# Two transformer blocks on one core: shorter chains in the first block, and an output projection that begins with six tiles of heads

## Chip, cores and metric

The kernel runs on one core of a Trainium2 chip. The metric is device time in microseconds (us), the median of the runs. A profile is one more execution, taken by the hardware profiler; its times count from the start of its span.

## What is computed

Two blocks on 512 tokens of width 1024, all in fp32. The first: an RMS norm, three branches (retention, neighbourhood attention, attention to 256 memory tokens) with gates, an output projection, and a mixture of experts with 16 experts in 4 groups, two experts a token. The second: two layers, each with three kinds of attention whose heads are concatenated, projected and normed, then a gated feed-forward network (FFN). Cut to the lines that matter here:

```python
mem_n = _rmsnorm(mem, g_mem)                  # used by the third branch only
grp_p = softmax(t @ w_rg + b_rg); exp_logits = t @ w_re + b_re     # router: 4 + 16 columns
x = _rmsnorm(x, g_final)                      # end of block 1 ("norm_first")
h = _rms(x, g_attn_pre[l]) * (1.0 + sc_a) + sh_a    # start of block 2
# heads of layer l: 4 mla, 8 gqa, 8 half heads of diff; layer 0 also for 256 context tokens
d = od[:, :, 0] - lam * od[:, :, 1]
d = _rms(d, g_diff_sub) * (1.0 - lam_init)
y = concatenate([y_mla, y_diff, y_gqa]) @ w_out[l]
x = x + gt_a * _rms(y, g_attn_post[l])
```

## The kernel before

Everything is feature-major: a tensor of 1024 features is 8 tiles (KT) of 128 partitions by 512 tokens (SEQ), or by 768 (ALL) with the 256 tokens of memory or context behind them (CTX). SyncE (SP) streams the weights in chunks of 1 MB (16 blocks of 128x128) through a ring of 3; a chunk is loaded when the one three before it has been released. Each engine has its program in order; semaphores join them. `begin()` is a barrier on the signals of TensorE (pe), ScalarE (act) and VectorE (dve), `begin(wait=False)` only counts the stage.

**Block 1, the stages in order on TensorE.** norm_x: ScalarE squares eight tiles (L443), TensorE sums all eight with a matrix of ones (`sums`, L420), ScalarE takes the root (L451), VectorE the reciprocal (L469) and the scaled tiles (L519). A second form of the same norm exists for other stages: `post_square` (L487) on ScalarE, `post_add` (L496) on VectorE, which adds up squares 0 to 6, and `post_sums` (L502, L504) with two matmuls. ret_qk (L675, L646) is 8 tiles from 4 chunks. Then norm_mem of the 256 memory tokens, a tiny lambda matmul (L2005), ret_v0 and ret_v1 (`values_pe`, L730), two chunks each, of which a token tile needs both. Rope and the branches follow. GpSimd (pool) loads ctxT behind norm_mem. After the branches: norm_moe; the router's logits, 32 matmuls with a 128x128 tile of h as weights and 20 moving columns (L2078); 32 transposes of h into h_tok (L2089), which ScalarE copies (L2318, behind two exponentials of the router) and GpSimd stores to DRAM; on VectorE a chain of some 60 small operations that choose experts. In its middle TensorE counts the choices ("places", L2095 and L2098, 14 matmuls), near its end it gathers slots (L2103). "unit experts" (L2617, after L2613 and L2616) is what SyncE waits for before it loads the first expert's chunks; "rows" (L2642) is what GpSimd waits for before it gathers the first token rows (L1928), and TensorE needs those (L2109). A loop over 23 units follows. At the end of the experts: eight squares, TensorE's L2191 (weighted sums of the first norm of block 2 folded with norm_first) and L2195 (plain sums for norm_first), ScalarE's roots L2374 and L2378, then its shifts (L2359), VectorE's reciprocal and scaled tiles (L2692). in2 (L675) starts with the first shifted tile.

**Block 2, one layer.** in2, values and norms, lifts and rope, then the heads, then out2, then the FFN. Heads (`heads_pe`, `heads_act`, `heads_dve`, `heads_pool`) are pipelined over n = 0 to 19: TensorE makes head n's turned scores (L1183) and products with the values (L1197) while it scores head n + 1 (L1162, L1170) for VectorE's maxima (L1265). ScalarE's order for a head: 8 exponentials (6 in layer 1; L1250) with the rounding of head n + 2's operands between them (L1095, L1109), the shifts of head n + 1 (L1222, L1225), the raw copy (L1237). GpSimd: the low parts of head n + 2 (L1139), then the weighing of head n - 1 (L1304) with the reciprocal that VectorE made (L1276). SyncE copies the next operands when a low part is done.

Matmuls of out2 and the FFN are split: a weight half-chunk w and an activation a are each a rounded part (fp32r, "high") and the rest ("low"), and three products w_high a_high, w_high a_low, w_low a_high are summed (`split_products`, L1642, L1643, L1644). ScalarE makes w_high (`high_part`, L1782), GpSimd w_low (`low_parts`, L1968), three places for them. out2 has m = 0 to 7 output tiles, one half-chunk each, k = 0 to 7 tiles of heads: 0, 1 of mla, 2, 3 of diff, 4 to 7 of gqa. Their high parts are ScalarE's (`out2_high_act`, L1718) and their low parts VectorE's (`out2_low_dve`, L1724). Between heads and out2: four barriers, the difference of the diff heads (L2741, VectorE), its norm (L443, L420, L451, L469, L519). In layer 0 a tile has two pieces of 512 and 256 columns, in layer 1 one of 512.

## Time and profile before

| what | us |
|---|---|
| median of 3 runs (3648.83 to 3658.9) | 3657.96 |
| the profiled execution's own time | 3652.61 |
| its span, first to last instruction | 3650.7 |
| TensorE matmuls busy | 3383.9 (93%) |
| VectorE, ScalarE, GpSimd busy | 1362.9, 888.3, 660.9 |
| mean granted TensorE clock | 0.962 of full |

In a timeline row: start, duration of the merged group, engine, line, operation, out<-in, how many, and in brackets the engine's idle time before it and what ended that. A duration of overlapping instructions reaches from the first start to the last end. An fp32 matmul shows as two instructions, a split one as three. The granted clock is 1.00 at 2.4 GHz and 0.50 at 1.2 GHz.

### The profile page before, as it was taken

What the parts mean: (1) busy time and instruction counts of PE and PEld (TensorE: products, weight loads), DVE (VectorE), ACT (ScalarE), POOL (GpSimd) and SP (SyncE); (2) the same over time, 40 slices, a digit from 0 to 9 for tenths busy, and PEclk for the clock granted to TensorE, in tenths of its full rate; (3) what the DMA queues carried; (4) which work ended last, traced back from release to release, by engine and by line L of the source; (5) the groups of instructions that cost most, each with busy time, mean ns of one, the idle gap of its engine ahead of it and who ended that gap; (6) DMA issues with size and microseconds to landing.
All of it is one profiled execution on the core that took longest, in us unless ns stands there. A gap on an engine that the chain in (4) does not pass through costs nothing. (4 is left out here: it accounts for less than half of the span.)

```text
span 3650.7 us, 33525 instructions
## 1 busy us (share of the span) xinstructions
PE 3383.9 (93%) x12414; PEld 2117.5 (58%) x12414; DVE 1362.9 (37%) x1961; ACT 888.3 (24%) x1558; POOL 660.9 (18%) x406
## 2 busy tenths in 40 slices
PE   7899999999899999899999789999989999789997
PEld 3344454444444444455665568888874666458886
DVE  2246348283201010407567561111142556741113
ACT  2020031110101010203356442222221245532222
POOL 0100020000000000101224222222210023334442
PEclk9999999999799999899999899999999999899999
DMA  4114315351688888411111001111111101112221
GB/s 156 57 46 184 138 35 200 123 197 70 228 321 329 320 324 317 150 46 35 22 29 46 35 35 58 69 68 58 59 45 70 42 16 38 34 65 96 92 92 58
DMA packets 68407, 402.15 MB, mean 110 GB/s; under 512 B 8736, under 2 KB 10144, under 8 KB 26320
## 3 DMA queue, kind: packets, MB, share of 16 engines
q1 hardware_dynamic: 58752, 364.16, 28.3%
q0 software_dynamic: 9552, 36.64, 2.7%
q8 instruction: 62, 1.02, 0.1%
q14 instruction: 41, 0.34, 0.0%
HBM read 369.04 MB, written 16.25 MB: 106 GB/s over the span
## 5 line engine op out<-in xcount | busy, mean ns | idle before, releaser
L1643 PE MATMUL ps<-arena_round 128*128 128x512 f32 (+1 forms) x1584 | 540.9, 354 | 0.0
L1968 POOL TENSOR_TENSOR arena_round<-ring,arena_round 128x1024 fp32r<-128x1024 f32 x148 | 357.2, 2414 | 743.7 <-ACT arena_round L1782 743.7
L646 PE MATMUL ps<-h,ring 128*128 128x512 f32 (+1 forms) x1152 | 429.2, 535 | 4.3 <-DVE mods L805 3.2
L1642 PE MATMUL ps<-h_round,arena_round 128*128 128x512 f32 (+1 forms) x1056 | 378.5, 358 | 13.5 <-DVE arena_round L580 13.3
L2116 PE MATMUL ps<-ring,arena 128*128 128x512 f32 x736 | 331.5, 600 | 13.6 <-DMA ring<-in_stream 11.2
L646 PEld LDWEIGHTS ps<-h,ring 128*128 128x128 f32 x1152 | 219.8, 191 | 213.9 <-issue 205.2
L1644 PE MATMUL ps<-h_round,arena_round 128*128 128x512 f32 (+1 forms) x1056 | 335.2, 359 | 0.0
L1643 PEld LDWEIGHTS ps<-arena_round 128*128 128x128 f32 x1584 | 298.3, 188 | 44.4
L1642 PE MATMUL ps<-arena_round 128*128 128x512 f32 x720 | 258.7, 359 | 21.8 <-DVE h L519 18.3
L1197 PE MATMUL ps<-work,arena 128*128 128x512 f32 (+1 forms) x560 | 269.7, 569 | 5.3 <-ACT work L1250 5.1
L1183 PE MATMUL ps<-arena_round 128*128 128x512 f32 (+2 forms) x504 | 245.7, 561 | 6.3 <-ACT arena_round L1225 6.3
L2116 PEld LDWEIGHTS ps<-ring,arena 128*128 128x128 f32 x736 | 137.4, 191 | 187.8 <-issue 154.6
L1642 PEld LDWEIGHTS ps<-h_round,arena_round 128*128 128x128 f32 x1056 | 198.8, 188 | 61.6 <-issue 13.4
L1265 DVE TENSOR_REDUCE stat<-ps 128x1 f32<-128x768 f32 (+1 forms) x200 | 167.6, 848 | 173.3 <-PE ps L1162 172.6
L1809 DVE TENSOR_TENSOR arena<-work,ps 128x512 f32<-128x512 f32 x66 | 37.9, 597 | 511.4 <-PE ps L1644 508.3
L779 DVE SCALAR_TENSOR_TENSOR work<-ring,arena 128x1024 f32<-128x1024 f32 x192 | 222.9, 1221 | 15.1 <-DMA ring<-in_stream 12.1
L1644 PE MATMUL ps<-arena_round 128*128 128x512 f32 x720 | 218.0, 357 | 0.0
L1782 ACT ACTIVATE arena_round<-ring 128x1024 fp32r<-128x1024 f32 x148 | 156.1, 1055 | 221.1 <-PE ps L1644 213.3
L1250 ACT ACTIVATE work<-ps 128x512 f32<-128x512 f32 (+1 forms) x280 | 157.9, 565 | 200.6 <-PE ps L1183 199.7
L1644 PEld LDWEIGHTS ps<-h_round,arena_round 128*128 128x128 f32 x1056 | 179.8, 188 | 20.1
L758 PE MATMUL ps<-h,ring 128*128 128x512 f32 x384 | 173.4, 603 | 7.8 <-ACT arena L2282 2.9
L1162 PE MATMUL ps<-arena_round 96*128 96x256 f32 (+3 forms) x648 | 162.6, 368 | 11.2 <-DVE work L1592 7.6
(295 smaller groups left out, 4169.0 us busy)
## 6 DMA issues: line engine op xcount, KB each, us to landing
ring<-in_stream SPq DMA_DIRECT2D x324, 1024.0 KB, 4.8
y_rows<-arena POOLq DMA_DIRECT2D x23, 512.0 KB, 7.9
arena<-arena SPq DMA_DIRECT2D x72, 96.0 KB, 2.2
arena<-arena SPq DMA_DIRECT2D x24, 192.0 KB, 3.0
x<-in_xT SPq DMA_DIRECT2D x4, 512.0 KB, 6.5
h_rows<-arena POOLq DMA_DIRECT2D x4, 512.0 KB, 3.6
arena<-in_trig POOLq DMA_DIRECT2D x2, 1024.0 KB, 5.7
arena<-arena SPq DMA_DIRECT2D x16, 128.0 KB, 2.4
```

The costliest lines, as they stand in the source:

```text
L646: mm = pe.matmul(ps[:, banks[pi], 0:cn], w, rhs(k, c0, cn), start=(k == 0), stop=(k == K - 1))
L758: mm = pe.matmul(ps[:, (2 * m + b) % 8, :], w, r(k, 0, SEQ), start=(k == 0), stop=(k == kk - 1))
L779: nc.vector.scalar_tensor_tensor(out=ada_product[:, s, :], in0=ring[:, n % RING, o:o + D], scalar=1.0, in1=c_rows[:, s, :], op0=ALU.mult, ...
L1162: mm = pe.matmul(ps[:, 2 * (u % 2) + c0 // SEQ, 0:cn], q[:, q0:q0 + P], k[:, k0 + c0:k0 + c0 + cn], start=(j == 0), stop=(j == len(product ...
L1183: mm = pe.matmul(ps[:, 4 + g % 2, 0:qn], k[:, t * P:(t + 1) * P], q[:, q0:q0 + qn], start=(i == 0), stop=(i == len(products) - 1))
L1197: mm = pe.matmul(ps[:, head_bank(l, n, part), 0:qn], head_values(n, t), prob[:, g % 4, 0:qn], start=first, stop=last)
L1265: nc.vector.reduce_max(stat[:, g % 8, 0:1], s, AX).then_inc(*maxed.on("heads", l, g))
L1642: pe.matmul(ps[:, banks[pi], 0:cn], wh, high[:, c0:c0 + cn], start=start, stop=False)
L1643: pe.matmul(ps[:, banks[pi], 0:cn], wh, low[:, c0:c0 + cn], start=False, stop=False)
L1644: return [pe.matmul(ps[:, banks[pi], 0:cn], wl, high[:, c0:c0 + cn], start=False, stop=stop) for pi, (c0, cn) in enumerate(pieces)]
L1968: nc.gpsimd.tensor_tensor(w_low[:, s, :], ring[:, c % RING, a:a + HALF * P], w_high[:, s, :].bitcast(F32), ALU.subtract).then_inc(low_spli ...
L2116: mm = pe.matmul(ps[:, bank, :], unit_h[:, k, :], w, start=(k == 0), stop=(k == KT - 1))
```

## The change

- norm_x and norm_mem use the form with VectorE's additions and two matmuls. The order is ret_qk, ret_v0, norm_mem's sums and lambda, ret_v1; VectorE and ScalarE scale the memory after their part of ret_v0; barriers between these stages go. ret_v1 uses banks 4 to 7.
- Router: w_router (20 columns) becomes the weights and h moves, 8 matmuls of 512 columns; ScalarE copies the 20x512 result and four transposes turn it, behind the first group of h_tok. Places: 5 matmuls. The three operations of "unit experts" move behind "units with weights", so they run while TensorE gathers the slots; what SyncE waits for comes after them.
- norm_first: VectorE adds the eight squares, TensorE sums once.
- out2: ScalarE makes the high part of tiles 4 to 7 behind the raw copy of heads 13 to 16 and of tiles 0, 1 behind heads 17, 18, where it also makes the first two weight parts; GpSimd makes the six low parts and two weight parts in the heads, one head later. TensorE takes the six tiles (EARLY) for m = 0 to 2 right behind the heads, with the diff sums (banks 6 and 7) after m = 1's first two, then the two diff tiles (LATE) for m = 0 to 2, then m = 3 to 7 whole. All barriers there go, and weight parts are made three m ahead. The values' buffer is laid out by pair of heads, so that weight parts can overwrite the pairs that are done.

The core of the diff (VectorE's mirrored calls and layout lines left out):

```diff
+        EARLY, LATE = (0, 1, 4, 5, 6, 7), (2, 3)
+        HIGH_AFTER = {MLA_H + GQA_H + 1 + j: 4 + j for j in range(4)}
+        HIGH_AFTER.update({HEADS - 3 + j: j for j in range(2)})
...
+                if n in HIGH_AFTER:
+                    out2_high_act(act, l, [HIGH_AFTER[n]])
+                if HEADS - 3 <= n < HEADS - 1:
+                    high_part(act, OUT2_FIRST[l], n - (HEADS - 3), None, None)
...
+                if HEADS - 2 <= n < HEADS:
+                    q = n - (HEADS - 2)
+                    pool.wait_ge(*before)
+                    low_parts(OUT2_FIRST[l], q, SPLIT_HALVES * l + q, None, 1)
+                    before = low_split, SPLIT_HALVES * l + q + 1
             pool.wait_ge(*before)
...
-        def out2_high_act(l, ks):
+        def out2_low_pool(pool, l, k, before):
+            for _, pi, c0, cn in out2_tiles(l, [k]):
+                pool.wait_ge(*act_moved.at("heads high", l, k, pi))
+                pool.wait_ge(*before)
+                nc.gpsimd.tensor_tensor(h_round[:, k, c0:c0 + cn], h[:, k, c0:c0 + cn],
+                                        heads_high[:, k, c0:c0 + cn].bitcast(F32), ALU.subtract)\
+                    .then_inc(*lowered.on("heads low", l, k, pi))
+                before = lowered.at("heads low", l, k, pi)
+            return before
...
+                if k in LATE:
+                    act.wait_ge(*normed.at(("diff", l), (k - 2) * (2 if with_context(l) else 1) + pi, "end"))
+                else:
+                    act.wait_ge(*weighted.at("heads", l, MLA_H - 1 if k < 2 else MLA_H + GQA_H - 1, "ctx" if pi else "main"))
                 nc.scalar.activation(heads_high[:, k, c0:c0 + cn], h[:, k, c0:c0 + cn], ACT.Copy)\
...
-            for m in range(OUT2_HALVES):
+            def banks(m):
+                return [(m * len(own) + pi) % 8 for pi in range(len(own))]
+            def products(m, ks):
+                for k in ks:
+                    if m == 0:
+                        for pi in range(len(own)):
+                            pe.wait_ge(*(fused if k in LATE else lowered).at("heads low", l, k, pi))
+                    ends_ = split_products(pe, banks(m), split_place(OUT2_FIRST[l], m), k, heads_high[:, k, :], h_round[:, k, :],
+                                           own, k == EARLY[0], k == LATE[-1])
+                if k == LATE[-1]:
+                    for pi, mm in enumerate(ends_):
+                        mm.then_inc(*streamed.on(("out2", l), m, pi))
+            def weights_split(m):
                 pe.wait_ge(low_split, SPLIT_HALVES * l + m + 1)
-                banks = [(m * len(own) + pi) % 8 for pi in range(len(own))]
+            weights_split(0)
+            products(0, EARLY)
+            weights_split(1)
+            products(1, EARLY[:2])
+            for part in ("main", "ctx")[:len(own)]:
+                pe.wait_ge(*act_moved.at("raw", l, HEADS - 1, part))
+            for j in range(len(job_of["diff", l])):
+                sums(pe, ("diff", l), job_of["diff", l], j, 6)
+            products(1, EARLY[2:])
+            weights_split(2)
+            products(2, EARLY)
+            for m in range(3):
+                products(m, LATE)
+            for m in range(3, OUT2_HALVES):
+                weights_split(m)
                 for pi in range(len(own)):
                     if m * len(own) + pi >= 8:
                         pe.wait_ge(*moved_at(("out2", l), m * len(own) + pi - 8))
-                for k in range(KT):
-                    if m == 0:
-                        for pi in range(len(own)):
-                            pe.wait_ge(*fused.at("heads low", l, k, pi))
-                    ends_ = split_products(pe, banks, split_place(OUT2_FIRST[l], m), k, heads_high[:, k, :], h_round[:, k, :], own,
-                                           k == 0, k == KT - 1)
-                for pi, mm in enumerate(ends_):
-                    mm.then_inc(*streamed.on(("out2", l), m, pi))
+                    elif banks(m)[pi] in (6, 7):
+                        for j in range(len(job_of["diff", l])):
+                            pe.wait_ge(*rooted.at(("diff", l), j))
+                products(m, EARLY)
+                products(m, LATE)
             chunks.block += OUT2_HALVES * HALF
         def out2_act(act, l):
...
-                if m + 2 < OUT2_HALVES:
-                    free = streamed.at(("out2", l), m - 1, len(own) - 1) if m else None
-                    high_part(act, OUT2_FIRST[l], m + 2, None, free)
-                else:
-                    high_part(act, FFN_FIRST[l], m + 2 - OUT2_HALVES, None, streamed.at(("out2", l), m - 1, len(own) - 1))
+                free = streamed.at(("out2", l), m, len(own) - 1)
+                if m + 3 < OUT2_HALVES:
+                    high_part(act, OUT2_FIRST[l], m + 3, None, free)
+                elif m < OUT2_HALVES - 1:
+                    high_part(act, FFN_FIRST[l], m + 3 - OUT2_HALVES, None, free)
                 for g, m_, pi, c0, cn in tiles(OUT2_HALVES, pieces_of):
...
-            norm_pe(pe, "norm_x", job_of["norm_x"])
+            post_sums(pe, "norm_x", job_of["norm_x"])
             begin(wait=False)
             run_plain(pe, "pe", "ret_qk", after_norm(pe, "norm_x"))
-            pe.wait_ge(*moved_at("ret_qk", 0))
+            begin(wait=False)
+            for g in (2, 3):
+                pe.wait_ge(*moved_at("ret_qk", g))
+            run_values(pe, "pe", "ret_v0")
+            begin(wait=False)
             pe.wait_ge(inputs_loaded, 16 * 6)
-            norm_pe(pe, "norm_mem", job_of["norm_mem"])
-            begin()
-            pe.wait_ge(*small.at("lambda products"))
-            pe.matmul(ps[:, 7, 0:2 * LAYERS], ones[0:32, :], cols[0:32, 40:40 + 2 * LAYERS], start=True, stop=True)\
...
+                pe.wait_ge(*moved_at("ret_v0", g))
+            post_sums(pe, "norm_mem", job_of["norm_mem"])
+            pe.matmul(ps[:, 1, 0:2 * LAYERS], ones[0:32, :], cols[0:32, 40:40 + 2 * LAYERS], start=True, stop=True)\
                 .then_inc(*multiplied.on("lambda"))
-            run_values(pe, "pe", "ret_v0")
-            begin()
+            for g in (6, 7):
+                pe.wait_ge(*moved_at("ret_qk", g))
             run_values(pe, "pe", "ret_v1")
...
-            for t in range(4):
-                for k in range(KT):
-                    if t == 0:
-                        ready(k, 0)
-                    mm = pe.matmul(ps[:, 0, t * 20:(t + 1) * 20], h[:, k, t * P:(t + 1) * P], w_router[:, k, :],
-                                   start=(k == 0), stop=(k == KT - 1))
-            mm.then_inc(*multiplied.on("logits"))
+            for k in range(KT):
+                ready(k, 0)
+                mm = pe.matmul(ps[0:20, 3, :], w_router[:, k, :], h[:, k, 0:SEQ], start=(k == 0), stop=(k == KT - 1))
+            mm.then_inc(*multiplied.on("turned logits"))
             for t in range(4):
                 for half in range(2):
                     g = 2 * t + half
+                    if g == 1:
+                        pe.wait_ge(*act_moved.at("turned logits"))
+                        for q in range(4):
+                            mm = pe.transpose(ps[:, 0, q * 20:(q + 1) * 20], tmp[0:20, 6, q * P:(q + 1) * P], ident[0:20, 0:20])
+                        mm.then_inc(*multiplied.on("logits"))
                     bank = 4 + g % 4
...
-            for t in range(4):
-                for t2 in range(t + 1):
-                    pe.matmul(ps[:, 1, t * 16:t * 16 + 16], ones if t2 < t else cc("before"),
-                              R["both"][:, t2 * 16:t2 * 16 + 16], start=(t2 == 0), stop=(t2 == t))
-            for t in range(4):
-                mm = pe.matmul(ps[:, 1, 64:80], ones, R["both"][:, t * 16:t * 16 + 16], start=(t == 0), stop=(t == 3))
+            pe.matmul(ps[:, 1, 0:80], cc("before"), both_and_none, start=True, stop=False)
+            for t in range(1, 5):
+                mm = pe.matmul(ps[:, 1, t * 16:80], ones, R["both"][:, 0:80 - t * 16], start=False, stop=(t == 4))
...
-            for k in range(KT):
-                mm = pe.matmul(ps[:, 4, :], ones, tmp[:, k, :], start=(k == 0), stop=(k == KT - 1))
-            mm.then_inc(*summed.on("norm_first"))
+            pe.wait_ge(*fused.at("squares of two norms", KT - 1))
+            pe.matmul(ps[:, 4, :], ones, rstd[:, 1, :], start=True, stop=True).then_inc(*summed.on("norm_first"))
...
             begin(wait=False)
             roots(act, "norm_moe", job_of["norm_moe"], 0)
             begin(wait=False)
+            act.wait_ge(*multiplied.at("turned logits"))
+            nc.scalar.activation(tmp[0:20, 6, :], ps[0:20, 3, :], ACT.Copy).then_inc(*act_moved.on("turned logits"))
             act.wait_ge(*small.at("group distance"))
...
-                begin()
-                high_part(act, OUT2_FIRST[l], 0, None, None)
-                act.wait_ge(*weighted.at("heads", l, HEADS - 1, "ctx" if with_context(l) else "main"))
-                out2_high_act(l, range(2))
-                begin()
-                norm_act(act, ("diff", l), job_of["diff", l])
-                high_part(act, OUT2_FIRST[l], 1, None, None)
-                begin()
-                out2_high_act(l, range(2, 4))
-                out2_high_act(l, range(4, KT))
+                begin(wait=False)
+                jobs = job_of["diff", l]
+                for j in range(len(jobs)):
+                    act.wait_ge(*fused.at("difference", l, j // len(own)))
+                    squares(act, ("diff", l), jobs, j)
+                    if j == 1:
+                        high_part(act, OUT2_FIRST[l], 2, None, None)
+                    if j >= 1:
+                        roots(act, ("diff", l), jobs, j - 1, 6)
+                roots(act, ("diff", l), jobs, len(jobs) - 1, 6)
+                out2_high_act(act, l, LATE)
                 out2_act(act, l)
...
+            dve.wait_ge(*normed.at(tag, 1, "end"))
+            for k in range(1, KT):
+                dve.wait_ge(*squared.at(tag, 0, k))
+                if k > 1:
+                    dve.wait_ge(*fused.at("squares of two norms", k - 1))
+                nc.vector.tensor_tensor(rstd[:, 1, :], tmp[:, 0, :] if k == 1 else rstd[:, 1, :], tmp[:, k, :], ALU.add)\
+                    .then_inc(*fused.on("squares of two norms", k))
...
```

## Rows read from the trace of the kernel before

**Rows 1.** The page: busy time, the densest slices' transfers, the group of weight parts on GpSimd

```profile
PE 3383.9 (93%) x12414; PEld 2117.5 (58%) x12414; DVE 1362.9 (37%) x1961; ACT 888.3 (24%) x1558; POOL 660.9 (18%) x406
...
GB/s 156 57 46 184 138 35 200 123 197 70 228 321 329 320 324 317 150 46 35 22 29 46 35 35 58 69 68 58 59 45 70 42 16 38 34 65 96 92 92 58
...
L1968 POOL TENSOR_TENSOR arena_round<-ring,arena_round 128x1024 fp32r<-128x1024 f32 x148 | 357.2, 2414 | 743.7 <-ACT arena_round L1782 743.7
```

**Rows 2.** Timeline, layer 0, from the end of the heads to the first product

```profile
2030.26 0.70 PE L1197 MATMUL ps<-work,arena 128*128 128x256 f32 x2 [0.41 <-ACT work L1250]
...
2035.85 4.04 DVE L2741 SCALAR_TENSOR_TENSOR work<-work,cols 128x768 f32<-128x768 f32 x2 [0.93 <-POOL work L1304]
...
2056.43 0.77 PE L1642 MATMUL ps<-arena_round 128*128 128x512 f32 x1 [9.34 <-DVE h L519]
```

**Rows 3.** Timeline, layer 1, the same stretch

```profile
3157.97 1.97 PE L1197 MATMUL ps<-work,arena 128*128 128x512 f32 x4
...
3165.43 3.50 DVE L2741 SCALAR_TENSOR_TENSOR work<-work,cols 128x512 f32<-128x512 f32 x2 [1.47 <-POOL work L1304]
...
3182.45 0.77 PE L1642 MATMUL ps<-arena_round 128*128 128x512 f32 x1 [9.00 <-DVE h L519]
```

**Rows 4.** Timeline of TensorE, the first norm and the first products

```profile
8.55 9.06 PE L420 MATMUL ps<-work,con 128*128 128x512 f32 x16 [8.55 <-ACT work L443]
...
22.73 15.67 PE L675 MATMUL ps<-h,ring 128*128 128x512 f32 x32 [5.12 <-DVE h L519]
```

**Rows 5.** Timeline, the two norms at the end of the experts

```profile
1514.68 5.39 DVE L2692 SCALAR_TENSOR_TENSOR h<-x,cols,work 128x512 f32<-128x512 f32 x8
...
1517.43 0.69 ACT L2378 ACTIVATE work<-ps,cols 128x512 f32<-128x512 f32 x1 [6.18 <-PE ps L2195]
```

**Rows 6.** Timeline of TensorE, the memory norm, ret_v0 and ret_v1

```profile
79.43 3.62 PE L420 MATMUL ps<-work,con 128*128 128x256 f32 x16
...
89.70 30.06 PE L730 MATMUL ps<-ring,h 128*128 128x512 f32 x64
...
121.21 27.71 PE L730 MATMUL ps<-ring,h 128*128 128x512 f32 x64 [1.46 <-DMA ring<-in_stream]
```

**Rows 7.** Timeline, from the router to the first gathered rows

```profile
902.95 15.40 PE L2078 MATMUL ps<-w_router,h 128*128 128x20 f32 x64 [5.05 <-DVE h L519]
...
918.48 0.24 DVE L2559 TENSOR_TENSOR route<-ps,par 128x80 f32<-128x80 f32 x1 [11.04 <-PE ps L2078]
...
924.75 2.30 PE L2095 MATMUL ps<-route,con 128*128 128x16 f32 x20
...
928.55 0.17 DVE L2605 COPY route<-ps 128x16 f32<-128x16 f32 x1 [2.67 <-PE ps L2098]
...
931.55 0.18 DVE L2617 TENSOR_SCALAR numbers<-route 128x23 int32<-128x23 f32 x1
...
941.11 1.01 POOL L1928 DMA_INDIRECT arena<-h_rows,numbers  x1 [14.63 <-DVE numbers L2646]
...
945.79 1.94 PE L2109 MATMUL ps<-con,arena 128*128 128x128 f32 x8 [5.80 <-DMA arena<-h_rows,numbers]
```

**Rows 8.** Table by stretches: us, busy PE, PEld, DVE, ACT, POOL, granted clock, DMA share, GB/s

```profile
903.00:918.00 15.00, 14.72 (x64) 13.93 (x65) 4.43 (x7) 0.00 (x0) 0.57 (x1) 0.50 0.06 14
...
1998.00:2009.00 11.00, 10.57 (x40) 6.10 (x40) 9.06 (x9) 7.08 (x15) 5.64 (x4) 1.00 0.01 4
...
2066.00:2126.00 60.00, 59.51 (x342) 52.08 (x340) 7.65 (x17) 16.73 (x30) 23.12 (x8) 1.00 0.19 69
...
3190.00:3229.00 39.00, 39.00 (x170) 31.41 (x168) 7.28 (x8) 12.77 (x18) 22.34 (x8) 1.00 0.23 81
```

**Rows 9.** DMA issues, the last number is the median us to landing

```profile
arena<-h_rows,numbers POOLq DMA_INDIRECT x24, 5.7
```

**Rows 10.** Timeline, the first exponentials of two heads of layer 0

```profile
2010.95 1.18 ACT L1250 ACTIVATE work<-ps 128x512 f32<-128x512 f32 x2 [0.18 <-PE ps L1183]
...
2022.16 1.09 ACT L1250 ACTIVATE work<-ps 128x512 f32<-128x512 f32 x2 [0.19 <-PE ps L1183]
```

More of the change, by code:

```diff
@@ L315, in program @@
             at += 4 * w
-        for name, w in (("gm", 4), ("best", 4), ("gw", 4), ("em", 4), ("n", 16), ("units", 16), ("from", 16), ("to", 16),
+        for name, w in (("gm", 4), ("best", 4), ("gw", 4), ("em", 4), ("units", 16), ("from", 16), ("to", 16),
                         ("rank_of", 8), ("from_of", 8), ("steps_of", 8), ("place", 8), ("unit", 8), ("slot", 8),
-                        ("weight", 8), ("ue", UNITS), ("w", UNITS), ("both", 64)):
+                        ("weight", 8), ("ue", UNITS), ("w", UNITS), ("both", 64), ("n", 16)):
             R[name] = route[:, at:at + w]
             at += w
+        both_and_none = spread(R["both"], (1, 80))
         R["sel"] = route[:, at:at + 64].rearrange("p (t g e) -> p t g e", t=4, g=4)
@@ L2469, in _ @@
             run_plain(dve, 1, "ret_qk")
+            begin(wait=False)
+            for k in range(1, KT - 1):
+                post_add(dve, "norm_mem", 0, k, CTX)
+            run_values(dve, 1, "ret_v0")
+            begin(wait=False)
             norm_dve(dve, "norm_mem", job_of["norm_mem"])
-            begin()
             dve.wait_ge(*exped.at("lambda"))
```

82 lines of the change are left out of this document (43 added, 39 removed).

## The prediction

> **What bounds the kernel now.** I read the page first: TensorE is busy 3383.9 of 3650.7 us [rows 1], so a change can win only what is left, 267 us, and the matmuls that it deletes. VectorE, ScalarE and GpSimd have slack as averages, but every gap of TensorE is one of their chains. The timeline of each edited stretch then shows what ends each gap, and the table by stretches shows the granted clock: after a gap TensorE starts at the lower level (1.2 GHz). The last thing to read is the out2 stage of each layer: TensorE has nothing but the small sums of squares from the end of the heads to the first product, 25.5 us in layer 0 (2030.96 to 2056.43) and 22.5 us in layer 1 (3159.94 to 3182.45) [rows 2, 3].
>
> **The first norm.** Sixteen half-matmuls run from 8.55 to 17.61, paced by the squares at first [rows 4]. Now VectorE adds squares 1 to 6 while they come (about 0.64 us an add, an estimate from an eighth of VectorE's 5.39 us for eight such operations [rows 5]), ending near 12.7, and two matmuls follow. The old start gives their price at the lower clock, 0.86 us a half: 16.2 instead of 17.6. **Minus 1.4 us.** Bounds: 0, if the adds end 1.4 us later, and 3.1 at the full clock.
>
> **The memory norm moves behind ret_v0.** Before, TensorE goes from 79.43 to 89.70 with 3.6 us of sums and a wait for VectorE's scaling, then runs ret_v0 in 30.06 us; ret_v1's same 64 instructions take 27.71 (0.43 each), so 2.4 us were lost to the clock [rows 6]. Behind it stands a wait of 1.46 us for ring chunk 7, released only in ret_v0's last token tile. After: ret_v0 follows at once at full clock; the memory sums are four half-matmuls of 256 columns (3.62/16 x 4 = 0.9 us) plus the tiny lambda matmul, and lie inside those 1.46 us. The scaling, its square root and both table loads lie under ret_v1's 27 us; if that cover went, its 6 us would come back. GpSimd's load of ctxT is issued some 25 us later, ahead of rope1's products in its queue, which come after ret_v1 anyway. 10.3 + 2.4 = **minus 12.7 us**, bounds 10.3 and 12.7.
>
> **The router.** 64 half-matmuls of 20 columns take 15.4 us at granted clock 0.50, and VectorE starts at 918.48 [rows 7, 8]. After, 16 half-matmuls of 512 columns: four at 0.86 and twelve at 0.43 make 8.6 us, ending 911.6; ScalarE's copy 0.7 (ahead of both exponentials in its queue), four transposes 0.6 (those of h_tok's first group run during the copy). VectorE starts at 913.1: **minus 5.4**. If the narrow weights leave the clock at half, sixteen at 0.86 end at 916.7 and nothing is won (plus 0.2). I take the first, as streaming 512 columns is what lifted the clock in rows 4.
>
> **Places, units, gather.** 28 instructions between 924.75 and VectorE's copy at 928.55 [rows 7] become ten: 1.4 us at the same 0.133, minus 2.3. Three VectorE operations (1.4 us, up to 931.7) go behind the slots' operands and under their matmul: minus 1.4. Against that: TensorE waits before h_tok's last transposes and they may run at half clock (plus 1.2), and the expert number that the first three chunks wait for is ready only 3.4 us ahead of the gather of the first rows, not 9.4. That gather took 4.7 us alone (941.11 to 945.79) and the median gather beside ring loads 5.7 to landing [rows 7, 9]: plus 1.0 to 1.5; the other end is all three chunks first, 3.1 MB at the densest slice's 329 GB/s [rows 1], 9.6 less the lead: plus 7. I take 1.5. Together **minus 0.9**, bounds minus 3.7 and plus 4.5.
>
> **Two norms.** ScalarE takes the second root at 1517.43 before the shifts, though the scaled tile was ready at 1515.35 [rows 5]. One matmul instead of eight frees it near 1512: shifts and product start 2.6 us earlier. But TensorE then idles 4.4 us, about the 5.1 after which rows 4 show the first 32 instructions taking 15.67 instead of 13.8. 2.6 - 1.9 = **minus 0.7**, bounds minus 2.6 and plus 0.5. The seven VectorE adds (4.5 us) end at 1510.7, before the root they would hold up at 1511.3.
>
> **out2: what it costs in the heads.** ScalarE, behind the raw copy of heads 13 to 18, now also makes six high tiles; two operations of 512 columns take 1.18 us [rows 10], so a tile of 768 columns is 0.9 and one of 512 is 0.6. With heads 17 and 18 it makes a weight part too (1024 columns, about 1.05). What is queued behind them is the next head's first exponential, and TensorE waits for that: ScalarE was idle only 0.18 us before it [rows 10]. TensorE is busy 10.57 of 11 us there [rows 8], so nothing gives it back. Layer 0: 4 x 0.7 + 2 x 1.7 = 6.2; layer 1: 4 x 0.57 + 2 x 1.62 = 5.5. **Plus 11.7**, bounds 0 (the heads have slack that I don't see) and 16. GpSimd's low tiles (1.8 and 1.2 us by columns from 2.41 for 1024 [rows 1]) stand between a weighing and the next head's low part; GpSimd is busy 5.6 us of 11 in such a head [rows 8], so the following fill through SP's queue is at most 2 us later and still ahead of its reader: 0, and up to plus 2 for each of eight heads if not.
>
> **out2: what it gains.** A k-step of three products costs 1.05 us in layer 0 (342 instructions in 60 us, six a step) and 0.69 in layer 1 (170 in 39) [rows 8]. Before: gap, eight m, half clock at the start (2 us): 25.5 + 67.2 + 1.9 = 94.6 and 22.5 + 44.0 + 1.9 = 68.4. After, layer 0: from the heads' end TensorE has 18 early k-steps (18.9) and the diff sums (2.6, with 1.1 of waiting for the first root), 22.6 us. The late tiles are ready after about 24.5: 4.9 to the difference as before, then the old 20.5 to the first product less 2 (the difference operations, 4.04 us for two, ran beside GpSimd's weight part [rows 2]; with GpSimd idle I price them like the undisturbed ones of rows 5, 0.67 for 512 columns, so 1.0 for 768), plus 1.1 for two low pieces. Stall 1.9. 67.2 + 2.6 + 1.1 + 1.9 = 72.8: gains 21.8. Layer 1: 12.4 + 1.7 + 1.3 = 15.4 of work against late tiles at 21.2 (5.5 + 17.0, less 2.0 for the difference, plus 0.7) [rows 3]: stall 5.8, half clock behind it 1.9, the weight part of m = 3 another 0.9. 44.0 + 1.7 + 1.3 + 5.8 + 1.9 + 0.9 = 55.6: gains 12.8. **Minus 34.6**, bounds 25 (late chain 5 us later in both) and 39. The FFN's first weight parts keep their place behind m = 5 and 6.
>
> The row shows the slow difference beside GpSimd's work and no cause. The Trainium skill ("GPSIMD Engine Reference", Key points) says that GpSimd shares its SBUF interfaces with VectorE and contends with instructions of two SBUF inputs; by it the 4.04 falls as I priced it; if it stayed, each layer would gain 2 us less. By the same rule the heads' VectorE work is untouched (a reduction out of PSUM, a reciprocal of one input).
>
> **The sum.** -1.4 - 12.7 - 5.4 - 0.9 - 0.7 + 11.7 - 34.6 = -44.0 us. The profiled execution took 3652.6 us (span 3650.7); the median of the three runs is 3658.0, 5 us above it. Taken off the median: 3614.0.
>
> **Rivals.**
> 1. ScalarE's additions are hidden: the 11.7 us don't appear. For: ScalarE is busy only half of the heads. Against: the 0.18 us. Gives 3602.
> 2. Router at half clock, gather behind the chunks: 5.6 + 5.5 back, 3625. For: the clock was 0.50 in 15 busy microseconds; against: those streamed 20 columns.
> 3. GpSimd's tiles delay the fills and the weighings, by 2 us in eight heads of each layer: 32 us back, 3646, and if the late chain also slips, no change. For: the wait before each low part is short. Against: GpSimd idles half of each head [rows 8].
> 4. **Slower.** The new waits at the head boundaries let the clock fall in heads 14 to 19: six heads of 11.2 us (2010.95 to 2022.16 [rows 10]) and, with 6 tiles a head for 8, six of about 8.5: 118 us of stretch, nearly all TensorE, at twice the time: 112 us more, 68 net, so 3726; it decides from 44 us of extra time, about two fifths of the stretch. For: half clock follows the wait of 5.1 us [rows 4]. Against: heads with their small waits for ScalarE keep 1.00 [rows 8]. The Trainium skill ("TensorE: Matmul & The Clock Gate", A second HAM failure mode: psum-queue depth-cycling) says that frequent small idles between groups of matmuls can make the clock swing; rows 8 do not agree for the waits of before.
>
> **Chances.** Forecast 0.52, hidden 0.18, rival 2 0.15, rival 3 0.10, rival 4 0.03, 0.02 for the rest. A measurement tells 0.3% (11 us) from none. Faster takes in all but the last two and a fifth of rival 3: 0.93; same 0.04; slower 0.03. Range: from 3595 (hidden, and the best bounds of the small edits) to 3634 (the worst bounds of router, gather and late chain, or half of rival 3).
>
> **What the profile would show.** Right: ret_v0 starts within 1 us of ret_qk's end and lasts 27.7; VectorE's logits operation follows the router by 10 to 11 us; six early k-steps in the first microseconds behind the last head; heads longer by 5 to 6 us a layer; a wait of 1 to 3 us (layer 0) and 5 to 6 (layer 1) before the first late product. Wrong: heads of unchanged length (rival 1), 13.7 us for the router (2), a TensorE wait for L1139's low parts (3), a granted clock under 1.00 inside the heads (4).

## The result and the profile after

The changed kernel takes **3609.24 us** (median of 4, 3608.28 to 3611.31) against 3656.68 us for the kernel before (median of 4, 3648.83 to 3658.9): ratio 0.9873, 95% interval 0.9858 to 0.9888. The forecast was 3614.0, with 3595 to 3634. The profiled execution took 3608.93 us (span 3607.1, mean granted clock 0.969; before 0.962). The profiled executions lie 43.7 us apart.

The page first. TensorE's busy time fell by 29.7 us, its idle time by 13.9, and two groups changed places: the waits ahead of the out2 products (21.8 us before) are 8.6, those ahead of the heads' value products (5.3 before) 14.1, and behind these stands ScalarE's exponential. The first two rows are from the page before, the rest from the page after.

```profile
L1197 PE MATMUL ps<-work,arena 128*128 128x512 f32 (+1 forms) x560 | 269.7, 569 | 5.3 <-ACT work L1250 5.1
L1642 PE MATMUL ps<-arena_round 128*128 128x512 f32 x720 | 258.7, 359 | 21.8 <-DVE h L519 18.3
...
PE 3354.2 (93%) x12314; PEld 2091.4 (58%) x12314; DVE 1359.6 (38%) x1963; ACT 888.8 (25%) x1559; POOL 678.7 (19%) x424
...
L1203 PE MATMUL ps<-work,arena 128*128 128x512 f32 (+1 forms) x560 | 273.4, 576 | 14.1 <-ACT work L1256 13.9
...
L1660 PE MATMUL ps<-arena_round 128*128 128x512 f32 x720 | 258.9, 360 | 8.6 <-DVE h_round L1756 4.5
```

A page can't give terms. For those, TensorE's instructions of both traces were laid side by side: how much earlier the same instruction starts. The forecast's terms, added up to the same point, stand beside it.

| Point (time in the changed trace) | earlier by, measured | by the forecast |
|---|---|---|
| rope1 begins (138.3) | 11.5 | 14.1 |
| ahead of the router's norm (879.2), nothing edited since | 16.7 | 14.1 |
| VectorE's logits operation (897.2) | 21.3 | 19.5 |
| in the experts' loop (1066.5) | 22.2 | 20.4 |
| its end (1473.8), nothing edited since 1066 | 18.7 | 20.4 |
| behind the two norms (1521.0) | 18.6 | 21.1 |
| layer 0, end of the heads (2019.1) | 10.2 | 14.9 |
| layer 0, behind out2 (2097.0) | 33.7 | 36.7 |
| layer 1 begins (2732.2) | 32.6 | 36.7 |
| layer 1, end of the heads (3128.5) | 27.7 | 31.2 |
| the last norm (3588.2) | 43.6 | 44.0 |

**Start** (timeline of TensorE, with the row of VectorE's adds). It answers to [rows 4, 6]: the first sums begin at 13.78 and end where they did, while ret_v0 follows ret_qk and lasts 27.6 us, the memory sums lie behind it, and ret_v1 waits 0.34 us for its chunk.

```profile
8.96 4.67 DVE L497 TENSOR_TENSOR work<-work 128x512 f32<-128x512 f32 x6 [8.04 <-ACT work L488]
...
13.78 2.05 PE L503 MATMUL ps<-work,con 128*128 128x512 f32 x2 [13.78 <-DVE work L497]
15.62 1.91 PE L505 MATMUL ps<-work,con 128*128 128x512 f32 x2
...
80.40 27.63 PE L731 MATMUL ps<-ring,h 128*128 128x512 f32 x64
107.87 0.59 PE L503 MATMUL ps<-work,con 128*128 128x256 f32 x2
108.30 0.59 PE L505 MATMUL ps<-work,con 128*128 128x256 f32 x2
108.83 0.38 PE L2065 MATMUL ps<-cols,con 32*128 32x4 f32 x2
109.55 2.81 PE L731 MATMUL ps<-ring,h 128*128 128x512 f32 x6 [0.34 <-DMA ring<-in_stream]
```

**Router to first rows** (timeline, all engines). It answers to [rows 7]. The router takes 9.76 us, and VectorE's first operation begins 10.96 after the router's start (15.53 before). The places' ten instructions end 2.2 us behind their start. But from the gather's issue to TensorE's transposes it is 9.35 us, where it was 4.68: SP asks for three chunks from 914.45 on, 2.4 us ahead of the gather (8.3 before).

```profile
886.23 9.76 PE L2136 MATMUL ps<-h,w_router 128*20 128x512 f32 x16 [5.04 <-DVE h L520]
...
897.19 0.24 DVE L2627 TENSOR_TENSOR route<-ps,par 128x80 f32<-128x80 f32 x1 [5.97 <-PE ps L2145]
...
903.79 1.81 PE L2157 MATMUL ps<-route,con 128*128 128x64 f32 x8
...
914.45 1.42 SPq L1895 DMA_DIRECT2D ring<-in_stream  x3
...
916.88 1.01 POOL L1987 DMA_INDIRECT arena<-h_rows,numbers  x1 [11.77 <-DVE numbers L2714]
...
926.23 1.94 PE L2168 MATMUL ps<-con,arena 128*128 128x128 f32 x8 [10.48 <-DMA arena<-h_rows,numbers]
```

**Between heads 18 and 19 of layer 0** (timeline, ScalarE and TensorE). Between the raw copy and the next exponential, which TensorE waits for, stand the high tile's pieces (L1750) and the weight part (L1841): the wait is 1.93 us.

```profile
2008.26 0.39 ACT L1243 ACTIVATE con<-ps 128x256 f32<-128x256 f32 x1
2008.54 0.93 ACT L1750 ACTIVATE arena_round<-h 128x512 fp32r<-128x512 f32 x2
2009.36 1.04 ACT L1841 ACTIVATE arena_round<-ring 128x1024 fp32r<-128x1024 f32 x1
...
2010.31 1.07 ACT L1256 ACTIVATE work<-ps 128x512 f32<-128x512 f32 x2
...
2010.95 1.73 PE L1203 MATMUL ps<-work,arena 128*128 128x512 f32 x2 [1.93 <-ACT work L1256]
```

**out2** (timeline; the first four rows layer 0, the last two layer 1). It answers to [rows 2, 3]. The first product follows the last head, the two differences take 1.95 us (4.04 before), the first late product waits 1.0 us in layer 0 and 3.5 in layer 1, and the weight part of m = 3 costs 0.7.

```profile
2020.41 0.59 PE L1660 MATMUL ps<-arena_round 128*128 128x512 f32 x1
...
2025.57 1.95 DVE L2816 SCALAR_TENSOR_TENSOR work<-work,cols 128x768 f32<-128x768 f32 x2 [0.85 <-POOL work L1314]
...
2031.38 1.53 PE L421 MATMUL ps<-work,con 128*128 128x512 f32 x4 [0.96 <-ACT work L444]
...
2044.39 0.47 PE L1660 MATMUL ps<-arena_round 128*128 128x512 f32 x1 [1.01 <-DVE h_round L1756]
...
3151.55 0.79 PE L1660 MATMUL ps<-arena_round 128*128 128x512 f32 x1 [3.46 <-DVE h_round L1756]
...
3158.16 0.50 PE L1660 MATMUL ps<-arena_round 128*128 128x512 f32 x1 [0.68 <-POOL arena_round L2024]
```

### The profile page after: what moved, and what is told of

The parts are those of the page before. It is cut to its first block, busy times and chain, and to the rows that moved or that the text cites. A ratio compares the mean times of both kernels' runs of the same rounds, so it can differ in the third digit from the quotient of the medians.

```text
span 3607.1 us, 33350 instructions
## 1 busy us (share of the span) xinstructions
PE 3354.2 (93%) x12314; PEld 2091.4 (58%) x12314; DVE 1359.6 (38%) x1963; ACT 888.8 (25%) x1559; POOL 678.7 (19%) x424
## 4 chain that ended last, share of the span: by engine, by line
PE 77%; DVE 9%; DMA 6%; issue 4%; ACT 2%; POOL 1%; SPq 0%; DVEq 0%; ACTq 0%; POOLq 0%
PE ps L647 13%; PE ps L1660 9%; PE ps L1662 9%; PE ps L1661 9%; PE ps L2175 7%; PE ps L1203 6%; PE ps L759 6%; DMA ring<-in_stream 5%; PE ps L2190 3%; PE ps L1168 3%; DVE work L470 3%; PE ps L1189 3%; PE ps L731 2%; PE ps L676 2%; PE ps L2085 1%
## 5 line engine op out<-in xcount | busy, mean ns | idle before, releaser
L1660 PE MATMUL ps<-h_round,arena_round 128*128 128x512 f32 (+1 forms) x1056 | 378.9, 359 | 12.7 <-DVE arena_round L581 12.5
L1203 PE MATMUL ps<-work,arena 128*128 128x512 f32 (+1 forms) x560 | 273.4, 576 | 14.1 <-ACT work L1256 13.9
L780 DVE SCALAR_TENSOR_TENSOR work<-ring,arena 128x1024 f32<-128x1024 f32 x192 | 222.9, 1220 | 15.9 <-DMA ring<-in_stream 12.9
L1841 ACT ACTIVATE arena_round<-ring 128x1024 fp32r<-128x1024 f32 x148 | 156.1, 1054 | 259.1 <-PE ps L1662 259.1
```

Of the source, the lines that this page charges most:

```text
L780: nc.vector.scalar_tensor_tensor(out=ada_product[:, s, :], in0=ring[:, n % RING, o:o + D], scalar=1.0, in1=c_rows[:, s, :], op0=ALU.mult, ...
L1203: mm = pe.matmul(ps[:, head_bank(l, n, part), 0:qn], head_values(n, t), prob[:, g % 4, 0:qn], start=first, stop=last)
L1660: pe.matmul(ps[:, banks[pi], 0:cn], wh, high[:, c0:c0 + cn], start=start, stop=False)
```

## The experiments

The theory after the result: the mechanisms are those forecast, and the difference lies in sizes: ScalarE's order in the heads (+12.5 us, not 11.7), the gather (+4.7, not 1.5), two norm edits that gain nothing, out2 (-39.4, not -34.6), and some 5 us of scatter. (The expectation of e_no_out2 has -40.5 for out2; it rests on a misread lead at the end of layer 1's heads, 1.1 us too small.) The rivals are named with each run. Lengths of heads are distances between their raw copies; "the last seven" are those up to head 19.

**e_mid: ScalarE's additions in the middle of a head.**

```diff
-                if n in HIGH_AFTER:
-                    out2_high_act(act, l, [HIGH_AFTER[n]])
-                if HEADS - 3 <= n < HEADS - 1:
-                    high_part(act, OUT2_FIRST[l], n - (HEADS - 3), None, None)
+                    if n - 1 in HIGH_AFTER and j in (1, 4):
+                        out2_high_act(act, l, [HIGH_AFTER[n - 1]], j // 4)
+                    if HEADS - 2 <= n and j == 2:
+                        high_part(act, OUT2_FIRST[l], n - (HEADS - 2), None, None)
```

> The changed kernel with ScalarE's ten additions in the heads moved from behind the raw copy (where the next head's first exponential stands behind them) into the next head: a high tile's pieces behind its exponentials j = 1 and 4, a weight part behind j = 2 of heads 18 and 19. The work is the same, GpSimd's too. Theory (place in ScalarE's queue): the heads' +5.8 us (layer 0) and +6.7 (layer 1) were the next head's exponential waiting. In the middle of a head an exponential of 0.6 us comes every 1.1 us, so 0.5 of each addition is covered: pieces of 0.6 cost 0.1 each, weight parts of 1.05 cost 0.5 each, and 9 to 11 of the 12.5 us come back: 3599 us, ratio to before 0.984. Rival (GpSimd's low tiles and low parts, or the sheer sum of ScalarE's work, delay the heads): the heads stay within 2 us of what they are, 3607 to 3611.

3604.67 us (4 runs, 3599.51 to 3609.88), ratio 0.9862 (0.9845 to 0.9879): by the times alone not told from the changed kernel, and 5.7 us above the 3599 expected. The trace tells it. The last seven heads take 77.4 us in layer 0 (before 77.2, changed 83.0) and 59.9 in layer 1 (59.7, 66.3): 12.1 of the 12.5 us came back, with the same work on both engines. (In e_again, a second execution of the changed kernel, the same heads cost 10.8 us and not 12.5.) The rival is out. In layer 0, 1.9 us were given back by the first late product, and GpSimd's rows show where: its low half of weight part 1 (L2026) ends at 2021.1, and only then does it weigh head 19 (L1314), whose reciprocal had ended at 2019.0.

```profile
2018.73 2.39 POOL L2026 TENSOR_TENSOR arena_round<-ring,arena_round 128x1024 fp32r<-128x1024 f32 x1
...
2021.27 1.29 POOL L1314 TENSOR_TENSOR work<-work,route 64x512 f32<-64x512 f32 x1
...
2023.48 1.95 DVE L2818 SCALAR_TENSOR_TENSOR work<-work,cols 128x768 f32<-128x768 f32 x2 [2.91 <-POOL work L1314]
```

**e_no_out2: the second half undone.** Edit: the heads and the out2 stage are those of the kernel before, the norms, router, places and units those of the changed one.

> The changed kernel with its second half undone: heads and out2 stage as before, the first half's edits (norms, memory norm, router, places, units) kept. Theory (the parts add up, by the changed trace: heads +12.5, out2 -40.5): 28 us slower than the changed kernel, 3637 us, about 20 below the kernel before. By the terms of the prediction it would be 22.9 slower, 3632. Rival (the 5 us that the changed trace gained between 150 and 896 us, where nothing was edited, were chance, or another state of the clock): 3637 to 3642, and its trace has the stretch at the old length.

3637.03 us (5 runs, 3635.16 to 3640.73), ratio 0.9948 (0.9934 to 0.9962), 3637 expected. The second half is worth 27.8 us, where the forecast had 22.9; the first half 19.1, where it had 21.1. The parts, 39.4 less 12.5, add up to 26.9 and agree with it within the scatter. The rival spoke of the stretch before the router, where nothing is edited: 2.7 us shorter here than in the kernel before, between the two cases.

**e_units: the units' experts back ahead of the ranks.** Edit: the three operations ("units passed", "unit's expert", "unit experts") directly behind "last units", as before.

> The changed kernel with the three operations that make the units' experts moved back ahead of the ranks, so that SP can ask for the first chunks some 7 us ahead of the gather of the first rows, not 2.4. Theory (the gather's 9.35 us are contention with the three chunks): the wait from the gather's issue to TensorE's first transposes goes back to about 4.7 to 5.5 us, the chain ahead of it is 1.4 longer, net 2.5 to 3 us faster than the changed kernel: 3606. Rival (the gather is longer for another cause, such as the stores of h_rows just ahead of it): the wait stays near 9.3 and the kernel is 1.4 slower, 3611.

3607.8 us (5 runs, 3605.22 to 3616.95), not told from the changed kernel. Gather to transposes 4.41 us, and the first rows come 3.7 us earlier than the chain ahead would have them. Timeline, GpSimd's gather and TensorE:

```profile
916.43 1.02 POOL L1987 DMA_INDIRECT arena<-h_rows,numbers  x1 [12.95 <-DVE numbers L2714]
...
920.84 1.94 PE L2168 MATMUL ps<-con,arena 128*128 128x128 f32 x8 [5.54 <-DMA arena<-h_rows,numbers]
...
968.60 3.70 PE L2175 MATMUL ps<-ring,arena 128*128 128x512 f32 x8 [1.25 <-DMA ring<-in_stream]
```

The contention is shown. The last row says where part of it goes: TensorE waits for the ring later (1.25 us; 0.37 at this place in the changed kernel). By 1066 us 2.9 of 5.4 us are left of the lead over the changed trace.

**e_gather: SP asks for the second chunk behind the gather.**

```diff
                 sp.wait_ge(*streamed.at("chunk", n - RING))
+                if j == 1:
+                    sp.wait_ge(rows_loaded, 16)
                 load(n, expert_chunk(first, j))
```

> The changed kernel with one wait more on SP's queue: the second of the three chunks of the first expert is asked for only when the first rows have been gathered. Units' experts stay where the change put them. Theory (contention: one chunk of 1 MB beside the gather rather than three): the wait from the gather's issue to TensorE's transposes falls from 9.35 to some 6.5 us (4.41 in e_units, where all three were nearly in), the first rows come 2.9 us earlier, and chunk 2 still lands before its first use 14 us later: 3606 us. Rival (one chunk in front is as bad as three, since the gather's packets queue behind it): 9 us, no change, 3609; or the later chunks end what comes next, a new wait of TensorE for the ring in the first unit.

3608.17 us (4 runs, 3607.54 to 3613.53): no gain in the time. The gather takes 4.57 us to the transposes: better than expected, so one chunk ahead of it costs nothing, and the second and third are the whole of the 4.7 us. Here the rival's second half is right as well:

```profile
915.61 1.01 POOL L1989 DMA_INDIRECT arena<-h_rows,numbers  x1 [11.54 <-DVE numbers L2716]
920.18 1.94 PE L2170 MATMUL ps<-con,arena 128*128 128x128 f32 x8 [5.70 <-DMA arena<-h_rows,numbers]
...
968.72 3.70 PE L2177 MATMUL ps<-ring,arena 128*128 128x512 f32 x8 [1.46 <-DMA ring<-in_stream]
992.15 3.70 PE L2177 MATMUL ps<-ring,arena 128*128 128x512 f32 x8 [1.25 <-DMA ring<-in_stream]
```

Against the changed kernel TensorE is 6.05 us ahead at the first rows and 3.82 at 1066 us; these two waits, less the 0.37, are 2.3.

**e_small: first norm and two norms as before.** Edit: the sums of squares as 16 and 8 matmuls again, the adds on VectorE deleted.

> The changed kernel with two of the first half's edits undone: the first norm's sums (16 half-matmuls again, no adds on VectorE) and the two norms' (eight matmuls again for norm_first, no adds). Theory (by the changed trace both gained nothing: the first norm ended where it had and its successors ran 1 us longer at granted clock 0.50, and the two norms' 2.3 us were given back in the same way): 0 to 2 us faster than the changed kernel, ret_qk ends near 79.4 instead of 80.4. As the prediction had it (1.4 and 0.7 gained): 2.1 us slower, 3611.

3608.69 us (4 runs, 3605.72 to 3613.86), where 3611 would be had both gained what was forecast; the scatter is as large, so the trace must do. Undone, rope1 begins 0.7 us earlier, which is within the scatter: in e_again, where nothing is undone, it begins 1.3 us earlier. The first product behind the two norms begins 2.4 us later, and within its first seven half-matmuls all of that is back. So no gain of either edit shows.

**e_pool: a superfluous GpSimd operation beside the difference.** Behind head 19's weighing:

```diff
+            nc.gpsimd.tensor_tensor(w_low[:, s1, :], w_high[:, s0, :].bitcast(F32), w_high[:, s0, :].bitcast(F32), ALU.subtract)\
+                .then_inc(beside, 1)
+            pool.wait_ge(beside, l + 1)
```

> The changed kernel with one superfluous GpSimd subtraction of 1024 columns (2.4 us, two operands in SBUF) behind head 19's weighing, so that it runs beside VectorE's two difference operations, as the weight part's low half did before the change. Nothing that is used is computed by it. Theory (the difference of 4.04 us for two was GpSimd's contention, as was priced in the prediction): in layer 0 the two go from 1.95 to about 4 us, in layer 1 from 1.41 to about 3.5, and the late tiles come 2 us later. Rival (what changed is something else, such as the state of the operands' area): they stay at 1.95 and 1.41.

3613.2 us (one run). The differences take 3.68 us in layer 0 (1.95) and 3.15 in layer 1 (1.41). Timeline, layer 0, the weighing and the two that run together:

```profile
2025.99 0.73 POOL L1315 TENSOR_TENSOR work<-con 64x256 f32<-64x256 f32 x1
2026.76 3.68 DVE L2821 SCALAR_TENSOR_TENSOR work<-work,cols 128x768 f32<-128x768 f32 x2 [1.61 <-POOL work L1315]
2026.80 1.89 POOL L1342 TENSOR_TENSOR arena_round<-arena_round 128x1024 fp32r<-128x1024 f32 x1
```

VectorE pays 1.7 us for 1.9 us of GpSimd's, and against e_again the late tiles come 1.7 us later in both layers. The rival is out.

**e_mid2: one weight part earlier.** As e_mid, with weight part 0 in head 17, tile 0 and weight part 1 in head 18, tile 1 in head 19; early products in the order 4, 5, 6, 7, 0, 1.

```diff
+        TILE_IN = {MLA_H + GQA_H + 1 + j: 4 + j for j in range(4)}
+        TILE_IN.update({HEADS - 2 + j: j for j in range(2)})
+        PART_IN = {HEADS - 3: 0, HEADS - 2: 1}
```

> As e_mid, and with GpSimd's share of the last two heads lightened. In e_mid GpSimd was busy without a pause from the weighing of head 18 to the end of weight part 1's low half, so that head 19's weighing began 2.3 us after its reciprocal, and the sixth early tile came 1.1 us late. Now the first weight part is made in head 17, the second in head 18, tile 0 in head 18, tile 1 in head 19, and the early products take tiles 4 to 7 first. Theory (GpSimd's queue is next in line): head 19's weighing follows its reciprocal at once, the difference comes 2.3 us earlier against the end of the heads, and the kernel is 2 to 4 us faster than e_mid: 3601 us. Rival (the late tiles' chain doesn't end anything, or the weighings of head 17 now slip and the fills with them): no change against e_mid, 3605, or heads longer by 1 us each.

3606.22 us (4 runs, 3600.68 to 3607.53), its profiled execution 1.5 us under that of e_mid: no difference by the times, where 2 to 4 us were expected. In layer 0 the first late product comes 24.2 us behind the heads' end instead of 25.8, and the wait for the sixth tile is gone. The theory was half right: head 19's weighing now follows its reciprocal, but the reciprocal itself waits 2.34 us for head 18's weighing, which stands in GpSimd's queue behind tile 0 and weight part 1:

```profile
2014.04 2.37 POOL L2027 TENSOR_TENSOR arena_round<-ring,arena_round 128x1024 fp32r<-128x1024 f32 x1
2016.55 1.27 POOL L1315 TENSOR_TENSOR work<-work,route 64x512 f32<-64x512 f32 x1
2017.92 3.35 DVE L1287 RECIPROCAL route<-work 64x512 f32<-64x512 f32 x1 [2.34 <-POOL work L1315]
```

**e_best: e_mid2, e_units and e_small together.**

> e_mid2 with the units' experts back ahead of the ranks (e_units) and with the first norm's and the two norms' sums as before (e_small). Theory (the terms add): against the changed kernel 12.5 for the heads less 1 to 2 given back in the late chain, 3.7 for the gather, 0.7 for the first norm: 3609.2 - 15 = 3594 us, ratio to before 0.983. Rival (the earlier heads only meet a later wait): 3600.

**3597.44 us** (5 runs, 3591.07 to 3598.5), ratio 0.9837 (0.9824 to 0.9851): 11.8 us under the changed kernel, the intervals apart. The medians don't add up (e_mid2, e_units and e_small alone are 3.0, 1.4 and 0.5 us under it), so the terms must be read from the trace. There the lead over the first trace of the changed kernel is 2.2 us at the first rows, gone behind the two norms (0.4 behind), and 11.5 behind layer 1's out2: what pays is the heads. The gather's gain does not outlast the experts in this execution; which part of that is the ring and which scatter isn't shown.

**e_best2: tile 0 in head 17.** Edit: in e_mid2's table tile 0 stands at HEADS - 3.

> e_best with tile 0 moved once more, from head 18 to head 17, so that GpSimd has one task of the out2 stage in each of the last two heads. In e_best it made tile 0 and weight part 1 ahead of head 18's weighing, which began 2.4 us after its reciprocal could let it; head 19's reciprocal waited for that weighing, 2.3 us. Theory (GpSimd's order is what the late tiles' chain still waits for): head 19's reciprocal follows its raw copy at once, as in the changed kernel, the first late product comes some 22 us behind the heads' end in layer 0 (24.2 in e_mid2), and with the early products ending later than that the wait of 1.0 goes; layer 1's wait of 3.45 stays, where head 19 had no such delay: 1 to 2 us faster than e_best, 3596 us, within its scatter, so the trace decides. Rival (head 17, which already has preparations at j = 0 and 3, gets longer by up to 1 us a layer): no gain.

3595.41 us (5 runs, 3590.21 to 3599.95), ratio 0.984 (0.9825 to 0.9856): not told from e_best. Head 17 is no longer (11.36 us, 11.37 in e_best), and the reciprocal now waits for its raw copy alone:

```profile
2010.84 3.35 DVE L1287 RECIPROCAL route<-work 64x512 f32<-64x512 f32 x1 [1.87 <-ACT work L1244]
...
2022.46 1.53 PE L421 MATMUL ps<-work,con 128*128 128x512 f32 x4 [0.95 <-ACT work L444]
...
2035.47 0.47 PE L1661 MATMUL ps<-arena_round 128*128 128x512 f32 x1 [1.01 <-DVE h_round L1759]
```

But the late wait of 1.0 us didn't go, against my expectation: it was 1.0 in every version. Between the sums and the first late product TensorE has a fixed 12 us of products and the chain behind the sums takes 13. An earlier difference shortens only the wait ahead of the sums (1.42 in e_again, 1.39 in e_mid, 1.19 in e_mid2, 0.95 here).

**e_again: the changed kernel once more.**

> The changed kernel once more, unaltered, timed in the same call as e_best2. Theory (the 5.3 us that its trace gained between 138 and 879 us, the 3.0 that heads 3 and 7 of layer 0 lost, and about 1.5 of the last head's length are the clock's scatter between executions, not the change): the median is 3607 to 3611, and at least one of the three lengths comes out different by over 1 us in its profile. Rival (they belong to the code): all three as before.

3609.34 us (4 runs, 3607.36 to 3611.13). From rope1 to the router's norm (138.3 to 879.2) it took 1.3 us more than in the first trace; over the ten runs of this section, that stretch, which none of them edits, took 0.3 us less to 8.2 us more, and the one trace of the kernel before 5.3 more; nine of the ten are below that one. Head 7 of layer 0 took 17.70 us against 19.25, the last head 11.04 against 12.71. Head 3 stayed at 19.05 (17.5 before, in e_mid and in e_small). All three lengths that the theory named differ by over 1 us between two executions of one program. The medians are 0.1 us apart.

## Why the prediction was right, point by point

**The first norm** was forecast at -1.4 and came out at 0 to the first product and +1.0 behind it (in e_again -0.3 there). The estimate of 0.64 us an add was too low: an eighth of 5.39 us is 0.67 already, and the six took 4.67 us, 0.78 each, the last ending at 13.6, not 12.7. The four half-matmuls took 3.75 us, not 3.4. The rows I priced by were not the nearest: the eight operations of [rows 5] are independent and start 0.66 us apart, while each add here (0.69 us) reads the sum of the one before and starts 0.10 us behind its end. ScalarE doesn't pace them: its last two squares wait for the adds. e_small shows no gain.

**Memory norm**: -12.6 for -12.7. All three pieces came as worked out.

**Router**: -4.6 for -5.4. The clock rose within the stretch, but the sixteen half-matmuls took 9.76 us and not 8.6, since six to seven of them ran at the lower level and not four; over 886 to 896 the mean granted clock was 0.71. In the ten other traces the term is -4.4 to -5.6, so the miss is within the scatter. Rival 2's first half is out.

```profile
886.00:896.00 10.00, 9.77 (x17) 1.97 (x18) 4.79 (x9) 0.00 (x0) 0.58 (x1) 0.71 0.07 20
```

**Places, units, gather**: -0.9 for -0.9, and right by luck (its four terms, -2.3 - 1.4 + 1.2 + 1.5, make -1.0). The gather's +1.5 was the mis-sized term: 4.7, nearer to the bound of 7 than to the value taken. I had chosen by the median gather of [rows 9], a gather beside single chunks of a ring in steady state; here three chunks are asked for at once. What made the sum come out was not in it: by 1066 us 2.7 of the 4.7 were back. The kernel before, quicker to its first rows, waited for the ring 1.5 us in the first units (changed 0.8), which e_units and e_gather show in reverse; and its first 32 products took 16.92 us (15.78). That second part is scatter: in e_again the same products took 17.03 us, and of its loss only 0.5 us was back. Over the six other traces that leave this part as changed the whole term lies between 1.9 us gained and 1.2 lost.

**Two norms**: +0.2 for -0.7. The shifts and the product came 2.3 us earlier, for 2.6. The clock's term was the one that ate it, 2.4 for 1.9: behind a wait of 3.8 us (1.5 before) the first half-matmuls ran at the lower level, and 64 of them took 23.27 us for 20.88.

**Heads**: +5.8 and +6.7 for 6.2 and 5.5. The mechanism (what is queued behind ScalarE's additions is the next head's exponential) is shown by e_mid, and rival 1 is out. The sizes were right in part by luck. In layer 0 the four heads with a tile alone lost 1.4 us together and not 2.8 (0.4, 0.55, 0.2 and 0.2), and the last head made up for it with 3.1 instead of 1.7; in e_again, where it lost 1.5, layer 0 cost 4.1 us. In layer 1 the four lost 2.2 for 2.3, and the last head again 3.1 for 1.6. Of layer 1's 3.1 us, 1.46 are the wait; the rest is the granted clock, 0.57 over the four microseconds behind a wait of 2.2 us, where e_mid has 1.00. So rival 4's mechanism exists, in the last head of a layer, and not its size. The six traces with this code say how often: behind layer 1's wait of 2.17 us the clock fell in all six, behind layer 0's of 1.93 us in three (changed, e_gather, e_small) and not in three (e_again, e_units, e_pool). The Trainium skill ("TensorE: Matmul & The Clock Gate", A second HAM failure mode: psum-queue depth-cycling) speaks of a swing after repeated small idles; here the heads behind a wait of 1.45 us kept 1.00, and the last behind 2.17 us did not (columns as in [rows 8]; the first row is layer 0, behind its 1.93 us).

```profile
2011.00:2015.00 4.00, 4.00 (x7) 1.93 (x8) 3.76 (x2) 0.98 (x2) 3.78 (x3) 0.57 0.00 2
...
3117.00:3121.00 4.00, 4.00 (x15) 1.97 (x13) 3.54 (x2) 2.41 (x5) 0.00 (x0) 1.00 0.00 0
3121.00:3124.00 3.00, 1.01 (x4) 0.38 (x2) 1.55 (x2) 2.43 (x5) 2.11 (x2) 1.00 0.00 0
3124.00:3128.00 4.00, 3.82 (x6) 1.94 (x7) 2.46 (x1) 1.21 (x3) 3.78 (x3) 0.57 0.00 0
```

GpSimd's tiles delayed no fill (rival 3: no head of e_mid is longer than before by more than 0.2 us).

**out2**: -23.5 and -15.9 for -21.8 and -12.8. The mechanism held; layer 1's stall was the mis-sized part. In layer 0 the wait for the late tiles was 1.0 for 1.9, in layer 1 3.5 for 5.8, and the half clock behind it lasted seven matmuls. In layer 1 the late tiles came 19.9 us behind the heads' end and not 21.2. With the measured pieces its sum is 44.0 + 1.4 (sums) + 1.4 (their wait) + 3.5 + 1.4 (half clock) + 0.7 = 52.4 us, a gain of 16.0 where 15.9 were measured. The difference operations went from 4.04 to 1.95 us as priced. The Trainium skill ("GPSIMD Engine Reference", Key points) has GpSimd contend with VectorE's instructions of two SBUF inputs; the trace agrees, and e_pool brings the 1.7 us back.

**The sum**: 44.0 forecast, 43.7 between the profiled executions and 47.4 between the medians. That it came this near is in part luck: the terms' errors cancel (start and two norms +3.5, router +0.8, heads +0.8, against out2 -4.8), and so do the unedited stretches. There 138 to 879 us gained 5.3 and the stretch from layer 1's start to its first edited head 1.8, while the experts' loop from 1066 to 1474 lost 3.5, layer 0 ahead of its first edited head 2.5 (heads 3 and 7 alone 3.0) and the rest of layer 0 behind out2 1.1. The ten other traces scatter by such amounts; whether a part of the 5.3 belongs to the change can't be told, with one trace of the kernel before.

## What to carry to other kernels

Work handed to an idle engine costs by its place in that engine's queue, not by its amount: 22 ScalarE operations (14 in layer 0, 8 in layer 1) cost 10.8 to 12.5 us at the head boundaries and 0.4 in the middle of the heads. After each such move read the next queue (here GpSimd's order, then the ring, then the fixed distance behind the sums), since each took back a part. And price a transfer by one with the same company, not by its median.

## What was not expected of the hardware

- A gather of 128 rows took 4.4 to 4.7 us to its reader with no or one 1 MB load beside it and 9.0 to 9.5 us, in seven traces, with three asked for 2.4 us ahead of it.
- One GpSimd operation of 1.9 us, both operands in SBUF, lengthened VectorE's two by 1.7 us (1.95 to 3.68, and 1.41 to 3.15).
- The same instructions in the same order take different lengths in different executions: head 3 of layer 0 17.5 or 19.0 us, head 7 17.7 to 17.8 or 19.25. The changed code's last head of layer 0 took 11.04, 12.71 or 14.0 us behind the same wait of 1.93 us; over its first four microseconds behind the wait the granted clock was 1.00, 0.57 and 0.50.
